# Score tiles of a causal attention: the fourth masked key tile shares one with the second, masked tiles stand between whole ones, and denominators are summed for four score tiles at once

### Which function is being tuned?

```python
s = (einsum('bhqd,bhkd->bhqk', q_nope, k_nope) + einsum('bhqr,bkr->bhqk', q_rope, k_rope)) * 192 ** -0.5
p = softmax(where(query >= key, s, -inf), axis=-1).astype(v.dtype)
o = einsum('bhqk,bhkv->bhqv', p, v)
```

### What does the change do?

The fourth masked key tile (128 columns) goes into the same score tile as the second (384 columns), behind it, so a pair has 4g+3 score tiles. For g > 0 the order is all whole tiles but the last two, then the first masked one, a whole one, the second with the fourth, a whole one, the third. The denominators of a score tile are no longer added after every second one but after four (or what is left of a pair), and that batch is issued one score later: after the next tile's score and ahead of its value product. The buffers for exponentials go from four pairs to eight. The points at which the previous pair's denominators are spread, logarithms taken and outputs divided move by a tile or so.

```diff
--- before.py
+++ after.py
@@ -123,8 +123,18 @@
     _o += _kc * _nn
 WTOT = _o
 
+def key_order(g):
+
+
+    whole = [[(kt, 0, 0)] for kt in range(4 * g)]
+    m = [[(4 * g, 0, 0)], [(4 * g + 1, P, 0), (4 * g + 3, 3 * P, 3 * P)], [(4 * g + 2, 2 * P, 2 * P)]]
+    if g == 0:
+        return m
+    return whole[:-2] + [m[0], whole[-2], m[1], whole[-1], m[2]]
+
+
 QR = [13, 14, 15, 16]
-PT = [17, 0, 2, 36]
+PT = [17, 0, 2, 36, 28, 30, 32, 34]
 
 
 def block_end(name, g):
@@ -184,17 +194,16 @@
             for pl in range(2):
                 T.ring(('qr', g, hb * 2 + pl), 'F', F)
                 T.ring(('qs', g, hb * 2 + pl), 'F', F)
-        nkt = 4 * g + 4
+        ntile = 4 * g + 3
         for p in range(4):
-            for kt in range(nkt):
-                if (p, kt) == (0, 0):
+            for i in range(ntile):
+                if (p, i) == (0, 0):
                     T.ring(('s', g, 0, 0), 'S', S, 2)
-                if (p, kt) != (3, nkt - 1):
-                    T.ring(('s', g, p, kt + 1) if kt < nkt - 1 else ('s', g, p + 1, 0), 'S', S, 2)
-                if kt == 0:
+                if (p, i) != (3, ntile - 1):
+                    T.ring(('s', g, p, i + 1) if i < ntile - 1 else ('s', g, p + 1, 0), 'S', S, 2)
+                if i == 0:
                     T.tile(('o', g, p), 4, 2)
-                if kt == 1:
-                    T.tile(('sum', g, p), 6)
+            T.tile(('sum', g, p), 6)
             for hl in range(2):
                 T.tile(('rec', g, 2 * p + hl), 7)
         for kind, c in gate_order('mg', 'my', 4):
@@ -368,11 +377,14 @@
 
         def p_done(g, bi):
 
-            nkt = 4 * g + 4
-            p, kt = bi // nkt, bi % nkt
-            if kt >= nkt - 2:
+            p, i = divmod(bi, 4 * g + 3)
+            if i // 4 == g:
                 return T.full('sum', g, p)
-            return p_used, sum(4 * (2 * i + 1) for i in range(g)) + p * (nkt // 2 - 1) + kt // 2 + 1
+            return p_used, sum(4 * i for i in range(g)) + p * g + i // 4 + 1
+
+        def masked_count(g, p, kt):
+
+            return 16 * g + 4 * p + (1, 2, 4, 3)[kt - 4 * g]
 
 
         def pe_program(e):
@@ -516,26 +528,26 @@
                         proj(('qr', g, hb * 2 + pl), wv, 512 + pl * 128, qn)
                         proj(('qs', g, hb * 2 + pl), wv, 768 + pl * 128, qn)
 
-                nkt = 4 * g + 4
-                blocks = [(p, kt) for p in range(4) for kt in range(nkt)]
-
-                def score(p, kt):
-
-                    q0 = P * max(kt - 4 * g, 0)
-                    ksl = slice(kt * P, (kt + 1) * P)
-                    st_ = T[('s', g, p, kt)]
-                    claim('s', g, p, kt)
-                    pe.wait_ge(k_rope, kt // 4 + 1)
+                order = key_order(g)
+                ntile = len(order)
+
+                def score(p, i):
+
+                    st_ = T[('s', g, p, i)]
+                    claim('s', g, p, i)
                     pe.wait_ge(q_rope, 4 * g + p + 1)
-                    for hl in range(2):
-                        h = 2 * p + hl
-                        pe.wait_ge(*T.done('kt', kt // 4, h))
-                        pe.wait_ge(*T.done('qn', g, h))
-                        e.matmul(st_[:, hl, q0:TG], KT[:, h, ksl], AR[:, 5 + h, q0:TG], start=True, stop=False)
-                    for hl in range(2):
-                        rows = slice(64 * hl, 64 * hl + 64)
-                        ins = e.matmul(st_[:, hl, q0:TG], KR[rows, ksl], AR[rows, QR[p], q0:TG], start=False, stop=True)
-                    ins.then_inc(T.fills('s', g, p, kt), 1)
+                    for kt, q0, at in order[i]:
+                        pe.wait_ge(k_rope, kt // 4 + 1)
+                        for hl in range(2):
+                            h = 2 * p + hl
+                            pe.wait_ge(*T.done('kt', kt // 4, h))
+                            pe.wait_ge(*T.done('qn', g, h))
+                            e.matmul(st_[:, hl, at:at + TG - q0], KT[:, h, kt * P:(kt + 1) * P], AR[:, 5 + h, q0:TG], start=(kt == order[i][0][0]), stop=False)
+                    for kt, q0, at in order[i]:
+                        for hl in range(2):
+                            rows = slice(64 * hl, 64 * hl + 64)
+                            ins = e.matmul(st_[:, hl, at:at + TG - q0], KR[rows, kt * P:(kt + 1) * P], AR[rows, QR[p], q0:TG], start=False, stop=(kt == order[i][-1][0]))
+                    ins.then_inc(T.fills('s', g, p, i), 1)
 
                 def spread_sums(p, hl):
 
@@ -546,38 +558,46 @@
                         ins = e.matmul(T[key], SEL[:, hl if g else 2 + hl, :], AR[:, (19, 4)[i], :], start=(i == 0), stop=(i == 1))
                     ins.then_inc(T.fills(*key), 1)
 
+                def denominators(bi):
+
+                    p, last = divmod(bi, ntile)
+                    if last < 4:
+                        claim('sum', g, p)
+                    for i in range(last // 4 * 4, last + 1):
+                        for kt, q0, at in order[i]:
+                            if kt >= 4 * g:
+                                pe.wait_ge(p_masked, masked_count(g, p, kt))
+                            for hl in range(2):
+
+                                quad, m, first = (64 * hl + 32 * (i % 2), 32, i < 2) if g else (64 * hl, 64, i == 0)
+                                ins = e.matmul(T[('sum', g, p)][quad:quad + m, q0:TG], ONES[:, 0:m], AR[:, PT[(p * ntile + i) % 8] + hl, at:at + TG - q0],
+                                               start=first, stop=(i >= ntile - 2 if g else i == 2) and (kt, q0, at) == order[i][-1])
+                    ins.then_inc(T.fills('sum', g, p) if last == ntile - 1 else p_used, 1)
+
+                blocks = [(p, i) for p in range(4) for i in range(ntile)]
                 score(*blocks[0])
-                for bi, (p, kt) in enumerate(blocks):
+                for bi, (p, i) in enumerate(blocks):
                     if bi + 1 < len(blocks):
                         score(*blocks[bi + 1])
-                    r = kt - 4 * g
-                    q0 = P * max(r, 0)
-                    pt = PT[bi % 4]
-                    if r >= 0:
-                        pe.wait_ge(p_masked, 16 * g + 4 * p + r + 1)
-                    else:
-                        pe.wait_ge(*T.done('s', g, p, kt))
-                    if kt == 0:
+                    if bi and (i == 0 or i % 4 == 0):
+                        denominators(bi - 1)
+                    pt = PT[bi % 8]
+                    if i == 0:
                         claim('o', g, p)
-                    for hl in range(2):
-                        h = 2 * p + hl
-                        pe.wait_ge(*T.done('v', kt // 4, kt % 4, h // 4))
-                        ins = e.matmul(T[('o', g, p)][:, hl, q0:TG], V[:, kt, h * P:(h + 1) * P], AR[:, pt + hl, q0:TG], start=(kt == 0), stop=(kt == nkt - 1))
-                    if kt == nkt - 1:
+                    for kt, q0, at in order[i]:
+                        if kt >= 4 * g:
+                            pe.wait_ge(p_masked, masked_count(g, p, kt))
+                        else:
+                            pe.wait_ge(*T.done('s', g, p, i))
+                        for hl in range(2):
+                            h = 2 * p + hl
+                            pe.wait_ge(*T.done('v', kt // 4, kt % 4, h // 4))
+                            ins = e.matmul(T[('o', g, p)][:, hl, q0:TG], V[:, kt, h * P:(h + 1) * P], AR[:, pt + hl, at:at + TG - q0], start=(i == 0), stop=(i == ntile - 1))
+                    if i == ntile - 1:
                         ins.then_inc(T.fills('o', g, p), 1)
-                    if kt == 1:
-                        claim('sum', g, p)
-                    if kt % 2 == 1:
-                        for k in (kt - 1, kt):
-                            for hl in range(2):
-
-                                quad, m, first = (64 * hl + 32 * (k % 2), 32, k < 2) if g else (64 * hl, 64, k == 0)
-                                qk = P * max(k - 4 * g, 0)
-                                ins = e.matmul(T[('sum', g, p)][quad:quad + m, qk:TG], ONES[:, 0:m], AR[:, PT[(bi - kt + k) % 4] + hl, qk:TG],
-                                               start=first, stop=(k >= nkt - 2 if g else k == 3))
-                        ins.then_inc(T.fills('sum', g, p) if kt == nkt - 1 else p_used, 1)
-                    if p > 0 and kt in (1, 2 if g == 0 else 3):
-                        spread_sums(p - 1, int(kt > 1))
+                    if p > 0 and i in ((1, 2) if g == 0 else (2, 4)):
+                        spread_sums(p - 1, int(i > (1 if g == 0 else 2)))
+                denominators(len(blocks) - 1)
 
                 for i, (kind, c) in enumerate(gate_order('mg', 'my', 4)):
                     if kind == 'mg':
@@ -882,18 +902,19 @@
                 for h in range(0, 8, 2):
                     copy_out(AR[:, 5 + h, :], ('qn', g, h))
 
-                nkt = 4 * g + 4
-                for bi, (p, kt) in enumerate((p, kt) for p in range(4) for kt in range(nkt)):
```

(42 more changed lines are left out.)

### What does the profiler show before the change?

How to read it: one execution, slowest core, us unless ns; L and a number is a source line. 1 busy time by engine, 2 the same in 40 slices (tenths; PEclk the granted TensorE clock), 3 DMA queues, 4 the chain that set the end, 5 groups by cost and what they waited for, 6 DMA issues and landing times.

```text
span 1563.9 us, 21217 instructions; the slowest of 8 cores (1555.5 to 1563.9 us)
## 1 busy us (share of the span) xinstructions
PE 1396.9 (89%) x6804; PEld 596.7 (38%) x6804; DVE 719.3 (46%) x1151; ACT 782.1 (50%) x1235; POOL 80.6 (5%) x156
## 2 busy tenths in 40 slices
PE   4879998899889989898999998899899999997995
PEld 2324443344323444344432344344442234443442
DVE  6643555442654454624454345553344233545234
ACT  3446666133466774513356667341336657656133
POOL 0000000000000000000000000000000000000000
PEclk9889998999999999899999999999999999999998
DMA  7807668787652858798481275878847117565871
GB/s 141 146 3 126 118 113 166 152 145 154 103 132 55 147 99 149 153 154 178 82 166 54 50 139 109 150 150 151 175 78 146 35 28 133 110 111 107 155 139 54
DMA packets 38044, 186.00 MB, mean 119 GB/s; under 512 B 4641, under 2 KB 4769, under 8 KB 21042
## 3 DMA queue, kind: packets, MB, share of 16 engines
q0 software_dynamic: 21888, 152.18, 55.7%
q1 hardware_dynamic: 15762, 32.16, 6.6%
q10 hardware_dynamic: 288, 0.30, 0.1%
HBM read 321.33 MB, written 15.47 MB: 215 GB/s over the span
## 4 chain that ended last, share of the span: by engine, by line
PE 72%; ACT 10%; DVE 8%; issue 6%; DMA 3%; DVEq 0%; ACTq 0%; SPq 0%; POOLq 0%
PE psb L393 49%; PE psb L565 4%; PE psb L612 4%; PE psb L534 3%; PE psb L403 2%; PE psb L537 2%; DMA ws<-wstream 2%; ACT AR L892 2%; ACT Sbf L812 1%; PE psb L576 1%; DVE Sst L1043 1%; PE psb L546 1%; DVE xin L995 1%; PE psb L459 1%; PE psb L593 1%
## 5 line engine op out<-in xcount | busy, mean ns | idle before, releaser
L393 PE MATMUL psb<-Rb,ws 128*128 128x512 bf16 x2160 | 497.1, 383 | 20.9 <-ACT TMP L758 10.2
L393 PE MATMUL psb<-AR,ws 128*128 128x512 bf16 x2048 | 467.0, 383 | 19.4 <-DVE R L1273 10.1
L393 PEld LDWEIGHTS psb<-Rb,ws 128*128 128x128 bf16 x2160 | 208.7, 98 | 285.0 <-issue 54.6
L393 PEld LDWEIGHTS psb<-AR,ws 128*128 128x128 bf16 x2048 | 200.1, 99 | 273.2 <-issue 43.2
L892 ACT ACTIVATE AR<-psb 128x1024 bf16<-128x1024 f32 (+3 forms) x160 | 141.7, 894 | 93.2 <-PE psb L537 92.2
L919 ACT ACTIVATE TMP<-psb 128x512 f32<-128x512 f32 x128 | 73.6, 595 | 213.7 <-PE psb L393 207.8
L1290 POOL DMA_DIRECT2D ws<-wstream x152 | 80.4, 529 | 1433.7 <-PE psb L393 1276.6
L1257 DVE TENSOR_TENSOR AR<-TMP 128x512 bf16<-128x512 f32 x128 | 86.0, 689 | 112.9 <-ACT TMP L919 112.9
L565 PE MATMUL psb<-AR,V 128*128 128x512 bf16 (+3 forms) x320 | 88.0, 357 | 33.1 <-DVE AR L1191 14.2
L841 ACT ACTIVATE AR<-R 128x512 bf16<-128x512 f32 x64 | 40.2, 628 | 150.5 <-DVE R L1273 77.7
L534 PE MATMUL psb<-AR,KT 128*128 128x512 bf16 (+3 forms) x320 | 87.7, 357 | 4.5 <-DVE TMP L1179 4.5
(11 more groups left out here) (151 smaller groups left out, 1415.8 us busy)
## 6 DMA issues: line engine op xcount, KB each, us to landing
ws<-wstream POOLq DMA_DIRECT2D x132, 1024.0 KB, 8.7
AR<-x SPq DMA_DIRECT2D x16, 512.0 KB, 11.2
out<-TMP SPq DMA_DIRECT2D x32, 256.0 KB, 3.7
ws<-wstream POOLq DMA_DIRECT2D x8, 768.0 KB, 10.0
R<-h_spill SPq DMA_DIRECT2D x24, 256.0 KB, 4.6
ws<-wstream POOLq DMA_DIRECT2D x8, 512.0 KB, 5.1
ws<-wstream POOLq DMA_DIRECT2D x4, 800.0 KB, 7.1
h_spill<-TMP SPq DMA_DIRECT2D x12, 256.0 KB, 6.7
```

Of the source, the lines that this page charges most:

```text
L393: ins = e.matmul(T[key][0:m, :], wv[:, kc, col0:col0 + m], rhs[kc], start=(kc == 0), stop=(kc == n - 1))
```

### How long did it take before?

| | |
|---|---|
| time, median of 3 | 1565.4 us (1564.14 to 1602.45) |
| profiled execution, its own time | 1565.76 us |
| its span (slowest core) | 1563.9 us; all cores 1555.5 to 1563.9 us |
| TensorE busy | 1396.9 us (89%) |
| ScalarE busy | 782.1 us (50%) |
| VectorE busy | 719.3 us (46%) |
| TensorE in the chain that ended last | 72% of the span |
| attention of group 0, 65.0 to 104.5 us | TensorE busy 28.04 us, granted clock 0.83 |
| group 1, 427 to 484 us | TensorE busy 48.13 us, granted clock 0.92 |
| group 2, 791 to 869 us | TensorE busy 70.18 us, granted clock 1.00 |
| group 3, 1180 to 1282 us | TensorE busy 94.89 us, granted clock 1.00 |

### Did it help?

Faster: a run takes 0.94% less time than it did.

The kernel after the change takes 0.9906 of the time before, 95% interval 0.9877 to 0.9935: 1551.33 us in the profiled run and 1550.07 us in another, against 1564.14 to 1566.78 us before. Two more runs of it (1639.0 and 1720.98 us) had one die at a lower granted clock and are left out, as is the 1602.45 us run of before.

A forecast was written before the change was run, and what follows sets the result against it. TensorE was taken to bound the kernel where the change acts. The terms -8 - 2.5 - 3 - 2 + 4 - 1 summed to about -12 us, so 1553 us, range 1545 to 1563.

The forecast's parts named there:

- The masked tiles' part: Masked tiles: sharing a score tile -2.5 us, short tiles apart about -2 us in group 3, against +4 us of VectorE waits.
- the new place: Changes of head pair, groups 1 to 3: last denominators, one score later, fill TensorE's wait for the output copy, -3 us.
- group 0: Group 0 of the attention: the chain through logarithm, reciprocal and product still sets the pace, -1 us at most.
- Fewer batches: Denominators on TensorE: 40 batches of 80, same columns, 0.19 us saved per start and leave, about -8 us.
- The fear that eight in a row would run partly one after the other: Denominator batches partly serialise and give nothing; with VectorE's order holding masks back, 1570 us; no separate chance given.
- The shared score tile: Fourth masked tile in the second's score tile: removes 16 score rounds at about 0.15 us each, -2.5 us.
- Interleaving: Group 3: short masked tiles no longer follow each other, about -2 us.
- The charge of 4 us for VectorE's order: Groups 1 and 2: masks queue on VectorE behind copies, a layer norm chunk or the previous pair's product, together +4 us.

### Why was the prediction right, and where its steps were not?

**What made the kernel faster.** The place of the denominator matmuls and their number, both TensorE work. With batches of two tiles moved alone, from between a value product and a score to between a score's rotary matmuls and the next value product, the kernel took 1553.5 us for 1565.4 (ratio 0.9926, 0.9911 to 0.9942). With four tiles to a batch alone, in the old place, it took 1558.4 us (0.9956). With both and nothing else it took 1544.4 us (0.9861), below the 1550.1 to 1551.3 us of the whole change. The masked tiles' part gave none of the gain and took some of it back.

**The time and its direction: right, in part by luck.** Forecast 1553 us, between 1545 and 1563, for a gain of 12 us; the runs gave 1550 to 1551 us, 14.7 us less by the ratio. The sum came out near because its errors cancelled: the new place and group 0 gave far more than they were priced at, and the masked tiles' part, forecast to pay about as much as it costs, cost several us.

**Fewer batches, forecast as 40 fewer at 0.19 us each, 8 us: right.** Measured alone 1558.4 us, 6.9 us less by the ratio. A batch of eight matmuls behind a value product cost 0.63 us (0.08 to enter it beyond the value product's own 0.44 us, 0.55 to leave it) for two batches of 0.41 us, so 0.19 us for each that went away. The fear that eight in a row would run partly one after the other did not come true.

**The new place, forecast only as a cover for the wait on the output copy, 3 us: wrong.** The premise was that the last denominators of a pair now fill the time in which TensorE waits for the copy of the pair's outputs. But that batch stood between the pair's last value product and the next pair's first one before the change as well, only ahead of a score and not behind it. So the wait did not move, 1.2 to 1.4 us per group in groups 1 to 3 for 1.3 before. What the place really gave was priced at nothing. A batch of four matmuls costs 0.41 us behind a value product and 0.33 us behind rotary matmuls. Call the full array, 64 rows of it (rotary) and 32 columns of it (the ones of groups 1 to 3) three kinds of matmul. The old order changed kind four times in a tile with a batch: value product, ones, score, rotary, value product. The new order changes three times: score, rotary, ones, value product. Each change shows as 0.08 to 0.11 us between starts beyond the columns: 0.52 us from a value product to ones where the next score comes after 0.44, and 0.32 or 0.33 us for one pass of 512 columns, half of 0.44, before another kind. The Trainium skill, in TensorEngine Tiling (Array Packing), Key Properties, says that "Changing tiling mode (not just tile) drains the TensorE"; the traces agree in that each change cost about 0.1 us, and do not show whether the array empties in it. What they show is when weights are loaded. In group 3, for a score behind a value product, both on the full array, the load mostly starts 0.21 us ahead of the matmul; at all changes of kind, in all eight kernels, it starts at most 0.03 us ahead. One load takes 0.10 us, as much as a change costs. Whether the load that is no longer hidden is the cause was not tested.

**And a second, smaller part of the place.** Before, the exponential of many tiles was a near miss. In every other tile TensorE had only a value product and a score, 1.29 us, between the end of that tile's score and its value product, and the exponential took 1.02 us besides the way to ScalarE and back: in one such tile of group 3 it ended at 1217.11 us, and the value product started at 1217.26 us, 0.37 us behind the rotary matmuls instead of 0.32. No wait is listed for it. Group 3 has 17 such gaps of 0.37 us before, on the slowest core. With batches of two in the new place every exponential has a batch inside that time, and none of the 17 is left. With each batch one tile later but still behind a value product nothing was gained, 1565.5 us. With each batch between a score's full-array and rotary matmuls, which saves the change of kind but gives only every other exponential the extra time, the 17 gaps stayed and 8.0 us were gained (1559.6 us, ratio 0.9949; 7 us were forecast before the run), between none and the 11.6 us of the new place. The intervals of the last two overlap a little, but groups 2 and 3 are 1.1 us shorter each in the new place. The change itself has batches of four, so half of its exponentials still have no batch beside them, and 5 such gaps are left in its group 3. By these prices, as an estimate, the saved changes of kind are 80 times 0.08 us, 6.4 of the 11.6 us of the place; the gaps are 0.9 us in group 3 (17 times 0.05). The rest is not accounted for.

**Group 0, forecast at 1 us at most: wrong.** The forecast let the chain through logarithm, reciprocal and product set the pace there. From the first score to the last value product group 0 took 36.8 to 39.2 us on the eight cores before and 31.6 to 33.6 us after, at a granted clock of 0.82 and 0.83 on the two slowest cores: about 5 us, a third of the gain. TensorE's listed waits there stayed (11.4 us before, 11.8 after), so what shrank is its own work and the small gaps in it. The median of the eight cores fell from 38.1 to 34.3 us with four tiles to a batch alone, and to 35.1 us with the new place alone. The cause beyond that stays open.

**The shared score tile, forecast 2.5 us: in part. Interleaving, forecast 2 us in group 3: wrong.** With the shared tile and the masked tiles left at the end, the medians of the eight cores were 0.9 us shorter in group 3 and 0.8 in group 2 than with separate tiles, and 1.1 longer in group 1; the whole, 1546.9 us, is not told apart from 1544.4. (Between these two kernels the points at which denominators are spread and outputs divided also move by a tile.) Interleaving then made groups 1, 2 and 3 longer by 2.8, 1.9 and 1.1 us.

**The charge of 4 us for VectorE's order: right in size, wrong in where.** TensorE's waits for masks in groups 1 to 3 rose from 11.2 to 15.5 us, but by only 0.5 us in group 1, where most was charged, and by 3.5 us in group 2. There three waits of 1.5 us arise where the previous pair's output product of 1.23 us stands ahead of the first mask on VectorE. With the masked tiles last, the mask waits of the three groups are 7.7 us. All of TensorE's waits in them are 22.3 us then and 28.0 us with interleaving, which is what interleaving cost.

**What stays open.** The attention stages of all four groups shrank by about 19 us (272.3 to 253.1 us on the slowest cores), the kernel by 14.7. With four tiles to a batch alone the same difference is larger, 12.5 us in the stages for 6.9 us of the kernel. What is left of a core's span without the stages differs between cores of one run by more than what is missing: 1285.2 to 1291.6 us before, 1284.3 to 1296.4 us after, on all eight cores. Most of that spread lies ahead of the first score, 56.4 to 65.1 us before and 57.4 to 66.4 us after. No run was made to separate it. Which of the placing effects acts at changes of pair was not separated either.

### What carries over to other kernels?

Where TensorE bounds a loop that mixes full-array matmuls with ones on part of the array, count the changes of kind per round from the starts in the timeline and put the partial ones next to each other; here moving the batches gave at least as much as halving their number. If a batch can be moved freely, put it between a score and the value product that needs its exponential, where it also gives the exponential time. Moving masked or short tiles apart can cost more than it saves if another engine's program order puts a long instruction ahead of their mask: look at that order first.

### What did the runs show that was not expected?

- Eight matmuls with ones, in four groups of 32 columns of the array, cost 0.55 us from start to next start, four of them 0.33 us: the second four add 0.22 us, one pass of 512 columns, so the four of a set run side by side, and a second set costs no further start.
- Going from 64-row rotary matmuls to 32-column ones matmuls takes 0.32 us, as long as going from them to a full-array product. So two kinds of part side by side save no change in themselves; the gain is that ones no longer stand between two full-array products.
- At a change of kind the weights are not loaded ahead (0.00 to 0.03 us, where between full-array matmuls it is mostly 0.21 us), and one load takes 0.10 us.
- The loss behind a late exponential was 0.05 us in 17 tiles of group 3 (0.37 for 0.32 us between starts), and the list of waits did not show it.
